# Pacing the adding transfers of a decoder step by TensorE's products, in another order

**Profiler page.** One profiled execution on the slowest core, in us unless ns is written; L12 is line 12 of the kernel. 1 busy time (PEld: TensorE's weight loads), 2 busy tenths in 40 slices (PEclk: granted clock), 3 DMA queues, 4 the chain that ended last, 5 costly groups with the idle time before them and its releaser, 6 DMA issues.

```text
span 3067.6 us, 48951 instructions
## 1 busy us (share of the span) xinstructions
PE 2931.6 (96%) x18050; PEld 2534.0 (83%) x18050; DVE 2196.4 (72%) x4249; ACT 449.5 (15%) x1081; POOL 274.8 (9%) x304
## 2 busy tenths in 40 slices
PE   8999999999989999999999999898999899999997
PEld 7788887787547995778999999787998887999986
DVE  6899753444757765349788888676987776778776
ACT  3100022111542002220011111110111000000013
POOL 0000100100030000004000000232001330000021
PEclk9999999999999999999999999899999999999999
DMA  7222225340247215724332323799326999254322
GB/s 238 74 83 83 79 77 159 92 136 16 68 145 272 83 56 192 239 66 148 125 111 97 126 101 119 231 209 222 111 97 229 205 271 252 84 171 155 105 72 96
DMA packets 369875, 421.39 MB, mean 137 GB/s; under 512 B 15768, under 2 KB 335900, under 8 KB 367055
## 3 DMA queue, kind: packets, MB, share of 16 engines
q1 hardware_dynamic: 317642, 334.50, 33.4%
q0 software_dynamic: 52096, 85.09, 12.4%
HBM read 380.50 MB, written 107.25 MB: 159 GB/s over the span
## 4 chain that ended last, share of the span: by engine, by line
PE 87%; DMA 5%; DVE 4%; issue 2%; ACT 1%; SPq 0%; DVEq 0%; ACTq 0%
PE ps L2158 19%; PE ps L1511 13%; PE ps L2164 10%; PE ps L2242 9%; PE ps L1292 7%; PE ps L1624 6%; PE ps L2248 4%; PE ps L1259 3%; PE ps L1865 3%; DMA weight_ring<-in_w_ffn_gate 2%; PE ps L1872 2%; PE ps L1427 2%; PE ps L2078 2%; PE ps L1267 2%; PE ps L1923 2%
## 5 line engine op out<-in xcount | busy, mean ns | idle before, releaser
L2158 PE MATMUL ps<-xT_region_b,weight_ring 128*128 128x136 f32 x1848 | 244.4, 286 | 45.8 <-issue 38.4
L2158 PEld LDWEIGHTS ps<-xT_region_b,weight_ring 128*128 128x128 f32 x1848 | 231.9, 196 | 47.6 <-issue 39.2
L1511 PE MATMUL ps<-xT_region_b,weight_ring 128*128 128x272 f32 x992 | 235.0, 393 | 0.3 <-issue 0.3
L1511 PEld LDWEIGHTS ps<-xT_region_b,weight_ring 128*128 128x128 f32 x992 | 188.2, 190 | 39.6 <-issue 0.9
L2164 PE MATMUL ps<-region_f 128*128 128x272 f32 x720 | 172.7, 393 | 2.3 <-DVE region_f L4118 1.7
L2164 PEld LDWEIGHTS ps<-region_f 128*128 128x128 f32 x720 | 134.9, 190 | 29.2 <-DVE region_f L4118 1.9
L2164 PE MATMUL ps<-xT_region_b,weight_ring 128*128 128x272 f32 x672 | 157.9, 392 | 0.0
L2164 PEld LDWEIGHTS ps<-xT_region_b,weight_ring 128*128 128x128 f32 x672 | 127.7, 190 | 26.3
L2727 ACT ACTIVATE region_c<-ps 128x136 f32<-128x136 f32 x102 | 29.0, 284 | 696.5 <-PE ps L2158 591.1
L2158 PE MATMUL ps<-xT_region_b 128*128 128x136 f32 x1008 | 127.9, 280 | 0.9 <-DVE xT_region_b L3911 0.9
L2158 PEld LDWEIGHTS ps<-xT_region_b 128*128 128x128 f32 x1008 | 122.4, 191 | 1.1 <-DVE xT_region_b L3911 1.1
(11 more groups left out here) (720 smaller groups left out, 6560.6 us busy)
## 6 DMA issues: line engine op xcount, KB each, us to landing
weight_ring<-in_w_ffn_gate SPq DMA_DIRECT2D x44, 1024.0 KB, 5.6
weight_ring<-in_w_ffn_up SPq DMA_DIRECT2D x44, 1024.0 KB, 7.2
weight_ring<-in_w_in SPq DMA_DIRECT2D x36, 1024.0 KB, 7.0
weight_ring<-in_w_ffn_down SPq DMA_DIRECT2D x32, 1024.0 KB, 5.2
weight_ring<-in_w_out SPq DMA_DIRECT2D x16, 1024.0 KB, 12.8
token_sums<-gated_spill POOLq DMA_DIRECT2D x12, 1088.0 KB, 13.8
token_sums<-token_sums POOLq DMA_DIRECT2D x46, 272.0 KB, 7.7
weight_ring<-in_w_ffn_down SPq DMA_DIRECT2D x32, 384.0 KB, 5.0
```

What stands on the lines that cost most here:

```text
L1511: mm = pe.matmul(q_bank(q, r), lhs[:, t * P:(t + 1) * P], rhs[:, t, :], start=(t == 0), stop=(t == 7))
L2158: mm = pe.matmul(deep_prod(r, m), lhs[:, t, :], rhs[:, t, :], start=(t == 0), stop=(t == 3))
```

**Starting point.**

| | before |
|---|---|
| median of 3 runs | 3069.23 us (3066.84 to 3069.81) |
| the profiled execution's own time | 3069.37 us |
| its span in the profile | 3067.6 us |
| TensorE busy | 2931.6 us (96%) |
| VectorE busy | 2196.4 us (72%) |
| GpSimd busy (issuing of transfers not counted) | 274.8 us (9%) |
| mean granted TensorE clock | 0.985 of full speed |
| queue of GpSimd's transfers (software) | 52096 packets, 85.09 MB, 12.4% of 16 engines' span |
| queue of SyncE's transfers (hardware) | 317642 packets, 334.50 MB, 33.4% of 16 engines' span |
| chain that ended last | PE 87%, DMA 5%, DVE 4%, issue 2%, ACT 1% |

**Reference program.**

```python
D_MODEL, D_FF = 2048, 5632      # 512 prompt tokens and 32 sample tokens, float32
def conv_ffn(h, prev, w_gate, w_up, cw, cb, w_down):
    g = h @ w_gate
    ext = jnp.concatenate([prev, g], axis=1)
    a = jax.nn.silu(causal_dwconv(ext, cw, cb)) * (h @ w_up)
    return a @ w_down, ext[:, ext.shape[1] - (FFN_CONV_W - 1):]
```

**Modification.** A tick is kept for the transfers: before every second one GpSimd waits until TensorE has completed the tick's number of products, and the tick then moves on by three; past the last gate and up step it counts the products of the whole stage instead. The two waits for a part's spilled tiles become four. A part's sums that read only its upper eight tiles (blocks b11, b12 and their negatives) are formed by 24 transfers once those tiles have been spilled, which is four steps earlier than the last; the other 40 follow when the last has been spilled, as before. The transfers are the same; the add into t2, which came in a round after the first adds, now goes with the first adds of the second set.

```diff
@@ -4481,15 +4481,25 @@
                 _, b12, _, b22 = quarters[r]
                 pool.wait_ge(s_prod, at_body(0, 0, n))
                 pool.tensor_tensor(b12, b22, b12, ALU.subtract).then_inc(s_hd, 1)
-            issued = [0]
+            issued, tick = [0], [0]
+            beside_gate_up = at_body(0, STEPS_GU - 1, 12)
+
+            def paced():
+                if issued[0] % 2 == 0:
+                    if tick[0] <= beside_gate_up:
+                        pool.wait_ge(s_prod, tick[0])
+                    else:
+                        pool.wait_ge(s_jp, tick[0] - beside_gate_up)
+                    tick[0] += 3
+                issued[0] += 1
 
             def copy(dst, src):
+                paced()
                 pool.dma_start(dst, src).then_inc(s_sum, 16)
-                issued[0] += 1
 
             def add(dst, src):
+                paced()
                 pool.dma_start(dst, src, accum_op=ALU.add, max_dma_last_dim=4352).then_inc(s_sum, 16)
-                issued[0] += 1
 
             def landed():
                 pool.wait_ge(s_sum, SUM0 + 16 * issued[0])
@@ -4508,38 +4518,52 @@
                 add(quarter_sums(part, r, 1), quarters_of(b)[0])
                 add(quarter_sums(part, r, 2), quarter_sums(part, r, 0))
 
+            def spilled_by(step):
+                pool.wait_ge(s_ast, X_DONE + 16 * (step + 1))
+                pool.wait_ge(s_nst, NST0 + 16 * step)
+                tick[0] = max(tick[0], at_body(0, step + 1, 6))
+
             for part in range(2):
-                last_step = (WHOLE[part] + 15) // 2
-                pool.wait_ge(s_ast, X_DONE + 16 * (last_step + 1))
-                pool.wait_ge(s_nst, NST0 + 16 * last_step)
                 b11, b12, b21, b22 = blocks_of(spilled(GATED, part))
                 n11, n12, n21, n22 = blocks_of(spilled(NEGATED, part))
                 t1, t2, t3, t4, less1, less4 = [block_sum(part, n) for n in range(6)]
-                direct = ((0, b11, n11), (1, b21, n21), (5, b22, n22))
-                later = ((4, t1, less1), (6, t4, less4))
-                for dst, src in ((t1, b12), (less1, n12), (t3, b22), (t2, b22), (t4, b21), (less4, n21)):
+                spilled_by(WHOLE[part] // 2 + 3)
+                copy(t1, b12)
+                copy(less1, n12)
+                quarters_copied(part, 0, b11)
+                landed()
+                add(t1, n11)
+                add(less1, b11)
+                quarters_less(part, 0, n11)
+                landed()
+                quarters_ended(part, 0, b11)
+                quarters_copied(part, 4, t1)
+                landed()
+                quarters_less(part, 4, less1)
+                landed()
+                quarters_ended(part, 4, t1)
+                landed()
+                spilled_by(WHOLE[part] // 2 + 7)
+                for dst, src in ((t3, b22), (t2, b22), (t4, b21), (less4, n21)):
                     copy(dst, src)
-                for r, b, less in direct:
+                for r, b in ((1, b21), (5, b22)):
                     quarters_copied(part, r, b)
                 landed()
-                for dst, src in ((t1, n11), (less1, b11), (t3, n12), (t4, n22), (less4, b22)):
+                for dst, src in ((t3, n12), (t2, less1), (t4, n22), (less4, b22)):
                     add(dst, src)
-                for r, b, less in direct:
+                for r, less in ((1, n21), (5, n22)):
                     quarters_less(part, r, less)
                 landed()
-                for dst, src in ((t2, less1), (t4, t1), (less4, less1)):
-                    add(dst, src)
-                for r, b, less in direct:
+                add(t4, t1)
+                add(less4, less1)
+                for r, b in ((1, b21), (5, b22)):
                     quarters_ended(part, r, b)
                 landed()
-                for r, b, less in later:
-                    quarters_copied(part, r, b)
+                quarters_copied(part, 6, t4)
                 landed()
-                for r, b, less in later:
-                    quarters_less(part, r, less)
+                quarters_less(part, 6, less4)
                 landed()
-                for r, b, less in later:
-                    quarters_ended(part, r, b)
+                quarters_ended(part, 6, t4)
                 landed()
             at = part_tiles[1].rearrange("p (m j) t -> p j m t", j=2)
             pool.wait_ge(s_ald[0], X_DONE + 16)
```

**Outcome.** The kernel now needs 1.3% less time.

The kernel after takes 3026.88 us (3026.46 to 3032.74, 3 runs) against 3069.23 us before: 42.35 us less, a ratio of 0.987 with a 95% interval of 0.9847 to 0.9892. The profiled execution's span fell from 3067.6 to 3025.1 us, TensorE's busy time from 2931.6 to 2926.5 us. So the work of TensorE is what it was, and 37.4 us of the 42.5 us are idle time. The bytes are the same too, 85.09 MB on GpSimd's queue; in the chain that ended last, the share of DMA fell from 5% to 2%.

The account below looks back on a forecast made before the run. TensorE was taken to bound the kernel, stalled by late weight slabs behind the sums' transfers. Stalls of 45.4 us plus at most 16.6 us of clock gave 62 us, two thirds back: 3069.2 - 41 = 3028 us, range 3004 to 3050.

Parts of the forecast that it names:

- What there was to be had: Gate and up products and first whole product: 45.4 us of stalls plus at most 16.6 us of lowered clock, 62 us.
- 45.4 us of waits: TensorE's waits on late weight slabs: 38.4 us in the gate and up products, 7.0 us at the first whole product.
- 16.6 us of lowered clock: Upper bound for lowered clock in three stalled windows: 40 x 0.16 + 40 x 0.17 + 43 x 0.08.
- Two thirds back: Of 62 us, 41 us regained; block adds, two at once, and catching up after landing waits still fill the engines sometimes.
- The stall of 5.71 us: TensorE idle from 2347 us, at the start of part 1, 5.71 us of 43, read as late weight slabs.
- the waits called issue: TensorE's waits read as late weight slabs: 38.4 us in gate and up products, 7.0 us at first whole product.
- That nobody waits for the sums: Sums are ready groups before use; moving them costs nothing while the end, 23rd whole-stage product, precedes the 44th.
- The other side, some 5 us lost in every step: Longer transfers delay slabs in some 14 steps, 5 us each: 70 us against 45 saved, about 3094 us; slower 0.08.

**Why the prediction was right.**

The change gained 42.35 us (3069.23 to 3026.88 us) where 41 us were forecast, because the cause was read correctly: the transfers that form the sums delayed the weight slabs, and TensorE waited for slabs that landed late. With 127 of 128 partitions of each transfer taken away, its issue kept, the old kernel took 3002.28 us in place of 3068.23 us, and TensorE did not idle once from 1935 to 2160 us, where it had idled 35.40 us. In that burst a slab of 1 MB took 16.3 us (gate) and 23.0 us (up) to land in the kernel before, 6.8 and 11.1 us after the change, 5.2 and 6.2 us with no such transfer about; and in the burst's three stalls TensorE started again within 0.2 us of the landing of an up slab.

That agrees with the Trainium skill, "DMA: Bandwidth & Descriptors", section "Issuing engines are not separate DMA queues": transfers issued from GpSimd and from SyncE run on the same DMA engines and interleave. Whether the engines themselves or the DRAM behind them is what runs short, no run here tells apart.

Point by point:

- **What there was to be had**: 45.4 us of waits plus at most 16.6 us of lowered clock, 62 us. The run without the bytes measured 65.95 us. There TensorE's busy time fell by 13.0 us (2931.6 to 2918.6 us), so the bound on the clock was near. What the sum missed lay in the same answer of the trace: 7.4 us in which TensorE waited for VectorE. The longer of these two waits, 5.7 us, was a late slab as well: a gate slab issued at 2348.76 us landed 22.33 us later, VectorE then formed its sums of weights from it, and TensorE started when these were done, at 2381.93 us.
- **Two thirds back**: 42.35 of 65.95 us is 64%. The size was right, its make-up was not, and that the parts came to two thirds is luck. By the profiled executions, the transfers' price and what the change took back of it are 42.7 and 31.4 us over the twelve steps that hold part 0's sums, 15.3 and 0.7 us beside part 1's second set up to the end of the gate and up stage, 6.8 and 8.7 us in the first down products. The stall of 5.71 us that the forecast counted for part 1 came back as one of 11.7 us in the window behind. By kind, the waits called issue gave 26.1 us (45.4 to 19.3), less than two thirds; the wait for VectorE gave its 7.4 us, the clock 5.1 us of busy time with the same 18050 matmuls.
- **What pace and earlier start each do**: the forecast named both and did not part the gain between them. With the pace alone, at the old order and start, the kernel took 3041.60 us, 26.6 us less than before; with the new order and the earlier start alone, unpaced, 3041.79 us, 26.4 us less. The pace took part 0's idle time from 35.40 to 6.74 us, but alone it leaves part 1 unfinished when the gate and up stage ends, and the first down products take 106.0 us in place of 87.0. With the earlier start they take 78.3 us with the pace and 78.4 us without it.
- **That nobody waits for the sums**: held. The last add now starts at 2615.3 us, 52 us later than before, and the first sums of part 1 are loaded at 2685.0 us; SyncE's queue shows no wait for sums.
- **The other side, some 5 us lost in every step**: not at that size. From 1740 to 1935 us TensorE is busy 195.00 of 195 us with part 0's first 24 transfers under way, paced or not. But spreading has a small price: from 2160 to 2345 us, where the kernel before idles 1.65 us, the kernel after idles 6.35 us beside part 1's first set (1.99 us with that set unpaced). Slabs that took 9.7 us (up) in place of 6.2 us came in time; in the stretches where they took 13.8 us (gate) and 19.8 us (up) TensorE stalled. Full engines alone do not cost: from 2015 to 2055 us of the kernel after the DMA share was 1.06, and TensorE was busy for all 40 us. What costs is a slab that lands after its product is due.

What is left of the price, 24.6 us by these two runs (3026.88 to 3002.28 us), lies by the profiled executions in two places: 14.6 us beside part 1's second set, with one stall of 11.7 us, and 11.3 us in the twelve steps before. In the first place the three kernels with the new order took 150.9 to 155.0 us, paced or not, and the pace with the old order 140.6 us; so it is likely the new order or the earlier start that loses there what the pace gains. Which of the transfers keeps that slab late was not tried.

**What to carry to other kernels.**

Background transfers that nobody waits for can still set the time, by delaying the loads that somebody does wait for: compare the landing time of those loads inside and outside the stretch before looking at the transfers themselves. Taking away their bytes but not their issue gives the whole price in one run (66 us here), and with it about the most that reordering them can bring. Spread them by a count that the consumer's progress drives, start them early enough to end at that pace, and check that the new end is ahead of its use; here each half alone gave about 26 us and both together 42. And compare kernels of different speed by the events of their work, not by windows of time: only so does it show that one stretch here gained nothing (151.6 to 150.9 us).

**What the runs showed of the hardware.**

- The transfers that form the sums hold the DMA engines longer for their bytes than SyncE's. GpSimd's queue moved 85.09 MB in 12.4% of 16 engines' span of 3067.6 us before, and 26.51 MB in 2.8% of 3000.0 us with one partition of each transfer left. The difference, 58.58 MB in some 296 us, is about 198 GB/s. SyncE's 334.50 MB took 33.4% of the span before, 326 GB/s. Whether it is the adding, DRAM at both ends or the sharing that makes the difference was not tried.
- Issuing took longer beside the bursts. Issuing one adding transfer out of the spilled negatives took GpSimd 3414 ns in the median before, up to 7902 ns, and 1552 ns after, at most 2222 ns. SyncE's issue of a slab of gate weights, 390 ns in the median, took up to 8593 ns before (at 2067.23 us, in a window with a DMA share of 1.11) and at most 410 ns after. What holds it up is not shown. The rows for SyncE, of the tile weight_ring from 1740 to 2500 us, first of the kernel before:

```profile
L1091 SPq DMA_DIRECT2D weight_ring<-in_w_ffn_gate x28: 368/390/8593, 1743.3 to 2424.8; - x28
```

and of the kernel after:

```profile
L1091 SPq DMA_DIRECT2D weight_ring<-in_w_ffn_gate x28: 368/376/410, 1742.8 to 2385.1; - x28
```

- In the windows from 1600 to 2810 us TensorE's mean granted clock was below 1.00 only in windows in which TensorE also idled, and that gave the stall a second price: in the kernel before 0.84 and 0.83 in the two 40 us windows with 14.48 and 13.38 us of idle time, and 1.00 from 1740 to 1935 us, where it was busy without a break. Not every idle stretch lowered it: with 3.30 us of idle time from 1935 to 1975 us of the kernel after it stayed at 1.00.
